# Filter slabs built with a 32-bit AND, and conv input regrouped in pieces of 1088 bytes

### Which function is being tuned?

```python
z = rms_norm(x, g_mix_pre) @ w_in              # columns q | k | v | glu_a | glu_b
u = ga * sigmoid(gb)                           # (tokens, 512)
a = band_attention(q, k, v, rel_bias)          # 8 heads, 9 chunks of 64 keys
c = depthwise_conv(u, w_dw, width=31) + b_dw   # causal, per channel
c = silu(group_layer_norm(c, ln_g, ln_b))      # 8 groups of 64 channels
x = x + rms_norm(concat(rms_norm(a), rms_norm(c)) @ w_out, g_mix_post)
x = x + rms_norm(memory_attention(rms_norm(x)), g_mem_post)
x = x + rms_norm(relu(rms_norm(x) @ w_up) ** 2 @ w_down, g_ffn_post)
```

### Which lines change?

1. **Slabs.** `same` becomes a 32-bit integer tile with all bits set on the diagonal and 0 elsewhere (the host makes -eye(32) as int32), and the slab is written as 32-bit words: `same` AND `wph`, both bf16 values of a pair at a time. The instruction has 9 x 32 x 2 = 576 words instead of 1152 bf16 values. `wph` is read through a bit cast.
2. **Column order.** A pair of columns belongs to one channel, so a slab's 128 columns run (channel, phase) and no longer (phase, channel). `cvo` reads the PSUM bank with a step of 4 floats for it and writes contiguous rows.
3. **Regrouping.** `ustage` becomes one layout (i, o, 136) for all groups, in `mix_flat[:, 1920:4096]`, with room for the 8 columns ahead; the 16 DMAs of `usp` now have one contiguous piece of 544 elements (1088 bytes) for each of 32 partitions. `U` is laid out (c, o). HALO's 16 DMAs are gone: HALO's `ga` writes `uH` (now in the tile `u32`), `ush` copies `uH` to the first 8 columns of `ustage`, a new DVE step `ust` saves the last 8 columns to `uH` for the next group.
4. **Group 0.** Its `usp` needs HALO's u, so it moves behind HALO's `ga`, on DVE and SP. Since `ustage` now reaches 128 elements into `mixT[:, 3, :]`, `ANT` of the last tile waits for `d_u` too. Both cache loads that land in `mixT` (`cmk` and `ck`) go into a function of their own behind the wait for group 0's `d_u`, and the weight loads wk0, wk1 and wv0 are issued ahead of them.
5. **Small.** `same` is loaded by SP; `far` lies in a statistics tile; `TURNS` has its counts raised by one or two where the steps were added or moved, and is else unchanged.

```diff
-    "more": {"d_more": 3, "d_jb": 1},
+    "more": {"d_more": 4, "d_jb": 1},
-    "cc": {"d_wph": 2, "d_ck": 3, "d_cv": 5},
+    "cc": {"d_wph": 1, "d_ck": 3, "d_cv": 5},
+    "ust": {"ut": 1},
...
-        if g >= 1 and g != SAMPLE:
+        if g in (1, 2, 3):
             steps += [("ush", g)]
...
-        if g != SAMPLE:
+        if g in (1, 2):
+            steps += [("ust", g)]
+        if g == HALO:
+            steps += [("ush", 0), ("ust", 0), ("usp", 0)]
+        if g in (1, 2, 3):
             steps += [("usp", g)]
...
-        uH = sbf[1][:, 128:256].rearrange("p (o i a) -> p o i a", o=4, i=4)
+        uH = u32[:].rearrange("p a b -> p (a b)").bitcast(BF16)[:, 0:128].rearrange("p (i o a) -> p i o a", i=4, o=4)
...
-        ustage = lambda g: uH if g == HALO else mixT[:, 4:8, :].rearrange("p o (i a) -> p o i a", i=4)
-        U4 = U[:].rearrange("p (o c) a -> p o c a", o=4)
+        ustage = mix_flat[:, 1920:4096].rearrange("p (i o a) -> p i o a", i=4, o=4)
+        U4 = U[:].rearrange("p (c o) a -> p c (o a)", c=4)
...
             def cv(g, cg):
                 oc, first = cg // 4, cg % 4 * 128
                 pe.wait_ge(*at("d_u", g, i=15))
-                if g == 0:
-                    pe.wait_ge(*at("d_u", HALO, i=15))
...
-                    m = mm(PA.of["cv", g, oc][:, first:first + 128], lhsT=U[:, cg, d:d + 128], rhs=w[:, d, :],
+                    m = mm(PA.of["cv", g, oc][:, first:first + 128], lhsT=U[:, cg % 4 * 4 + oc, d:d + 128], rhs=w[:, d, :],
...
             def ush(g):
-                dve.wait_ge(*at("cv_mm", g - 1, NCG - 1))
-                copy(out=U[:, :, 0:8], in_=U[:, :, 128:136]).then_inc(*up("ush", g))
+                if g == 0:
+                    dve.wait_ge(*at("u", HALO, 3))
+                else:
+                    dve.wait_ge(*at("ut", g - 1))
+                    dve.wait_ge(*at("wo2_ps", g - 1, 3))
+                copy(out=ustage[:, :, :, 0:8], in_=uH).then_inc(*up("ush", g))
+
+            def ust(g):
+                dve.wait_ge(*at("u", g, 3))
+                dve.wait_ge(*at("ush", g))
+                copy(out=uH, in_=ustage[:, :, :, 128:136]).then_inc(*up("ut", g))
...
-                    tt(out=ustage(g)[:, oc], in0=src.rearrange("p (a i) -> p i a", i=4),
+                    to = uH[:, :, oc, :] if g == HALO else ustage[:, :, oc, 8:136]
+                    tt(out=to, in0=src.rearrange("p (a i) -> p i a", i=4),
...
             def ANT(g, pi):
                 nq = rows(g)
                 dve.wait_ge(*at("an_ps", g, pi))
+                if pi == 3:
+                    dve.wait_ge(*at("d_u", g, i=15))
...
-                tt(out=slab[n % 2][:].rearrange("p d (o c) -> p (d o) c", o=4),
-                   in0=same[:].unsqueeze(1).to_broadcast([128, 4 * NSHIFT, 32]),
-                   in1=wph[:, cg, :].unsqueeze(2).to_broadcast([128, 4 * NSHIFT, 32]),
-                   op=ALU.mult).then_inc(*up("slab", g, cg))
+                tt(out=slab[n % 2][:].bitcast(I32).rearrange("p d (c h) -> p d c h", h=2),
+                   in0=same[:].unsqueeze(1).unsqueeze(3).to_broadcast([128, NSHIFT, 32, 2]),
+                   in1=wph[:, cg, :].bitcast(I32).rearrange("p (d h) -> p d h", h=2).unsqueeze(2).to_broadcast(
+                       [128, NSHIFT, 32, 2]), op=ALU.bitwise_and).then_inc(*up("slab", g, cg))
...
-                out = conv_rows(g)[:, :, oc * 128:(oc + 1) * 128].rearrange("p o (g c) -> p g o c", g=4)
-                bias = bdwb[:, oc * 128:(oc + 1) * 128].rearrange("p (g c) -> p g c", g=4)
-                tt(out=out, in0=PA.of["cv", g, oc].rearrange("p (g o c) -> p g o c", g=4, o=4),
-                   in1=bias.unsqueeze(2).to_broadcast([128, 4, 4, 32]), op=ALU.add).then_inc(*up("cv", g, oc))
+                tt(out=conv_rows(g)[:, :, oc * 128:(oc + 1) * 128],
+                   in0=PA.of["cv", g, oc].rearrange("p (c o) -> p o c", o=4),
+                   in1=bdwb[:, oc * 128:(oc + 1) * 128].unsqueeze(1).to_broadcast([128, 4, 128]),
+                   op=ALU.add).then_inc(*up("cv", g, oc))
...
             def usp(g):
 
                 sp.wait_ge(*at("u", g, 3))
+                sp.wait_ge(*at("ush", g))
                 if g >= 1:
-                    sp.wait_ge(*at("ush", g))
-                first, n = (0, 8) if g == HALO else (8, 128)
+                    sp.wait_ge(*at("cv_mm", g - 1, NCG - 1))
                 for i in range(4):
                     for c in range(4):
-                        load(out=U4[32 * i:32 * i + 32, :, c, first:first + n],
-                             in_=ustage(g)[32 * c:32 * c + 32, :, i, :]).then_inc(*up("d_u", g, i=4 * i + c))
+                        load(out=U4[32 * i:32 * i + 32, c, :],
+                             in_=ustage[32 * c:32 * c + 32, i].rearrange("p o a -> p (o a)")).then_inc(*up("d_u", g, i=4 * i + c))
...
-                load(out=same[:], in_=same_d).then_inc(*up("d_wph", i=1))
-                load(out=cmkb, in_=cmk.rearrange("(t p) c -> p t c", p=128)).then_inc(*up("d_ck", i=0))
-                load(out=cub, in_=cconv).then_inc(*up("d_ck", i=1))
-
-                pool.wait_ge(*at("d_u", 0, i=15))
-                load(out=ckb, in_=ck.rearrange("(t p) c -> p t c", p=128)).then_inc(*up("d_ck", i=2))
+                load(out=cub, in_=cconv).then_inc(*up("d_ck", i=0))
                 pool.wait_ge(*at("vrs"))
...
+            def caches_to_transpose():
+
+                pool.wait_ge(*at("d_u", 0, i=15))
+                load(out=cmkb, in_=cmk.rearrange("(t p) c -> p t c", p=128)).then_inc(*up("d_ck", i=1))
+                load(out=ckb, in_=ck.rearrange("(t p) c -> p t c", p=128)).then_inc(*up("d_ck", i=2))
+
             weights(BLOCKS[:NSLOT])
             caches()
-            weights(BLOCKS[NSLOT:])
+            weights(BLOCKS[NSLOT:NSLOT + 3])
+            caches_to_transpose()
+            weights(BLOCKS[NSLOT + 3:])
```

More of the change, by code:

```diff
@@ L7 @@
 F32 = mybir.dt.float32
+I32 = mybir.dt.int32
 BF16 = mybir.dt.bfloat16
@@ L289, in early_steps @@
     steps = in_proj([EARLY])
-    gate = [x for x in steps if x[0] in ("ush", "ga", "usp")]
+    gate = [x for x in steps if x[0] in ("ush", "ga", "ust", "usp")]
     return [x for x in steps if x not in gate] + gate
@@ L300, in main_steps @@
     own, rest = in_proj([0]), in_proj([HALO, SAMPLE])
[L301 to L304 removed]
+    steps += own[:8] + [("more",), ("ebl", 3), ("ebl", 4)] + own[8:12] + [("rows",)] + [("na", SAMPLE, 0, 0)] + own[12:16] + [("nt", SAMPLE, 0, 0)]
+    steps += [("na", HALO, 0, 0)] + own[16:20] + [("jbc",), ("ebd", 3), ("na", HALO, 1, 0)] + own[20:22] + [("nt", HALO, 0, 0)]
+    steps += [("na", HALO, 2, 0)] + own[22:] + [("nt", HALO, 1, 0), ("na", HALO, 3, 0), ("nt", HALO, 2, 0)]
     steps += [("vrs",), ("nt", HALO, 3, 0), ("cc",), ("wdl",)] + rest[:8]
[L306 to L307 removed]
+    steps += [("eb", 3), ("ebd", 4)] + [("lm", "m", mt) for mt in range(2)] + rest[8:23] + [("na", "m", 0, 3)]
+    steps += [("eb", 4), ("ebm",)] + rest[23:28] + [("na", "m", 1, 3), ("nt", "m", 0, 3)] + rest[28:] + [("nt", "m", 1, 3)]
     steps += [("ckT", t) for t in range(4)] + [("cmT", mt) for mt in range(2)] + [("cuT",)]
@@ L537, in named @@
             return name + "_last"
-        if name == "d_u" and key[0] == HALO:
-            return name + "_halo"
         if (step, *key) in EARLY_STEPS:
@@ L673, in build @@
         wph = sb("wph", [128, NCG, 4 * NSHIFT], BF16)
-        same = sb("same", [128, 32], BF16)
-        far = sb("far", [128, 8], F32)
+        same = sb("same", [128, 32], I32)
         lng = sb("lng", [128, 512], F32)
@@ L717, in build @@
         st_c = [sb("st_c%d" % i, [128, 32], F32) for i in range(2)]
+        far = st_c[0][:, 0:8]
         sba = sb("sba", [128, 512], BF16)
@@ L1446, in ebd @@
                 dve.wait_ge(*at("d_eb", jt))
-                tt(out=t, in0=t, in1=far[:].unsqueeze(2).to_broadcast([128, 8, 128]),
+                tt(out=t, in0=t, in1=far.unsqueeze(2).to_broadcast([128, 8, 128]),
                    op=ALU.subtract).then_inc(*up("eb_hi", jt, i=0))
@@ L1531, in u32_ @@
                 n, tail = GROUPS[g].n, nq_tail(g)
+                if g == 3:
+                    dve.wait_ge(*at("ush", g))
                 tt(out=utail(g)[:, oc, :], in0=projected(g).of["ga", g, oc][:, n - tail:n],
@@ L1736, in dn @@
                 tt(out=a, in0=a, in1=PB.of["dn", g, c, half, ti][0:r, :], op=ALU.add).then_inc(*up("acc", g, c, half, ti))
-            part = {"const": const, "jbc": jbc, "vrs": vrs, "ebd": ebd, "ebm": ebm, "na": na, "nt": nt, "mvt": mvt, "v1": v1, "vt": vt, "ush": ush,
+            part = {"const": const, "jbc": jbc, "vrs": vrs, "ebd": ebd, "ebm": ebm, "na": na, "nt": nt, "mvt": mvt, "v1": v1, "vt": vt, "ush": ush, "ust": ust,
                     "q": q, "ga": ga, "u32": u32_, "S": S, "PV": PV, "AN": AN, "ANT": ANT, "cv": cv, "cvo": cvo, "cvs": cvs, "cpA": cpA, "cpB": cpB, "cpC": cpC,
@@ L1756, in more @@
                 load(out=valid[:], in_=valid_d).then_inc(*up("d_more", i=0))
```

(3 more changed lines are left out.)

15 lines of the change are left out of this document (8 added, 7 removed), and 18 rows, old and new, of the table TURNS.

### Where does the old version spend its time?

How to read it: one execution, slowest core, us unless ns; L and a number is a source line. 1 busy time by engine, 2 the same in 40 slices (tenths; PEclk the granted TensorE clock), 3 DMA queues, 4 the chain that set the end, 5 groups by cost and what they waited for, 6 DMA issues and landing times.

```text
span 1264.2 us, 20605 instructions; the slowest of 8 cores (1246.2 to 1264.2 us)
## 1 busy us (share of the span) xinstructions
PE 1077.6 (85%) x6640; PEld 538.8 (43%) x6748; DVE 628.2 (50%) x918; ACT 684.7 (54%) x1519; POOL 102.5 (8%) x153
## 2 busy tenths in 40 slices
PE   3859864679968899999998699999898799999997
PEld 2435532234436434444454344444354344444443
DVE  2454867623718751432559655534468652353113
ACT  3443675456457755553457765654358764536333
POOL 2020000000200000010010101011000000000000
PEclk9959966899978688899999899999899899999999
DMA  9999654593997328549597978989975143357441
GB/s 185 187 144 143 116 130 109 90 226 69 185 226 191 67 79 155 105 84 196 172 175 197 254 157 196 237 179 272 253 250 184 67 150 135 109 199 237 169 153 67
DMA packets 102808, 205.34 MB, mean 162 GB/s; under 512 B 20946, under 2 KB 77184, under 8 KB 91536
## 3 DMA queue, kind: packets, MB, share of 16 engines
q0 software_dynamic: 72176, 148.05, 54.2%
q1 hardware_dynamic: 30528, 55.98, 15.4%
HBM read 211.20 MB, written 49.54 MB: 206 GB/s over the span
## 4 chain that ended last, share of the span: by engine, by line
PE 57%; DMA 11%; DVE 10%; ACT 10%; issue 9%; SPq 1%; ACTq 0%; POOL 0%; DVEq 0%; another core or an unknown queue 0%; POOLq 0%
PE p_PB L852 15%; PE p_PB L1104 12%; PE p_PA L858 10%; PE p_PA L852 10%; DMA s_ring<-w_in 3%; PE p_PA L1104 2%; DMA copies<-s_ring 2%; DMA s_ring<-wdn 2%; DVE s_slab L1585 2%; PE p_PA L972 2%; PE p_PT L915 2%; PE p_PA L1011 1%; ACT s_junk L1159 1%; DMA s_U<-s_mixT 1%; ACT s_P L1259 1%
## 5 line engine op out<-in xcount | busy, mean ns | idle before, releaser
L852 PE MATMUL p_PB<-s_hnB,s_ring 128*128 128x512 bf16 (+1 forms) x1060 | 244.5, 383 | 2.9 <-ACT s_tCB L1392 1.0
L1104 PE MATMUL p_PB<-s_ring,s_hid 128*128 128x512 bf16 x870 | 211.9, 397 | 11.6 <-ACT s_hid L1394 5.2
L852 PEld LDWEIGHTS p_PB<-s_hnB,s_ring 128*128 128x128 bf16 x1088 | 107.2, 100 | 122.6 <-issue 21.8
L1736 DVE TENSOR_TENSOR s_acc<-s_acc,p_PB 128x512 f32<-128x512 f32 x84 | 57.0, 685 | 193.8 <-PE p_PB L1104 193.7
L852 PE MATMUL p_PA<-s_UV,s_ring 128*128 128x512 bf16 x625 | 145.8, 392 | 5.1 <-DMA s_ring<-w_in 2.3
L1392 ACT ACTIVATE s_tCB<-p_PB 128x512 f32<-128x512 f32 (+1 forms) x160 | 82.1, 513 | 110.5 <-PE p_PB L852 105.5
L1104 PEld LDWEIGHTS p_PB<-s_ring,s_hid 128*128 128x128 bf16 x896 | 89.4, 101 | 121.5 <-issue 39.8
L858 PE MATMUL p_PA<-s_ring,s_mixT 128*128 128x512 bf16 x498 | 117.3, 389 | 4.9 <-DVE s_mixT L1677 1.8
L852 PEld LDWEIGHTS p_PA<-s_UV,s_ring 128*128 128x128 bf16 x640 | 63.7, 100 | 84.0 <-issue 20.7
L1585 DVE TENSOR_TENSOR s_slab<-s_same,s_wph 128x1152 bf16<-128x1152 bf16 x64 | 84.5, 1351 | 22.7 <-PE p_PA L1011 22.7
L972 PE MATMUL p_PA<-s_UV,s_KR 128*128 128x256 bf16 x320 | 63.2, 300 | 30.5 <-ACT s_P L1256 14.6
(11 more groups left out here) (245 smaller groups left out, 1420.6 us busy)
## 6 DMA issues: line engine op xcount, KB each, us to landing
s_ring<-copies POOLq DMA_DIRECT2D x60, 1024.0 KB, 6.6
copies<-s_ring POOLq DMA_DIRECT2D x27, 1024.0 KB, 13.6
s_ring<-wup POOLq DMA_DIRECT2D x16, 1024.0 KB, 16.0
s_ring<-wdn POOLq DMA_DIRECT2D x16, 1024.0 KB, 17.9
s_ring<-w_in POOLq DMA_DIRECT2D x10, 1024.0 KB, 17.0
s_xt<-xh SPq DMA_DIRECT2D x16, 512.0 KB, 11.5
y<-s_acc SPq DMA_DIRECT2D x14, 512.0 KB, 4.2
s_gbc<-gpost SPq DMA_DIRECT2D x12, 512.0 KB, 10.7
```

The lines of the kernel that those rows point to most:

```text
L852: m = mm(out[:, 0:n], lhsT=w[:, kc, oc * 128:(oc + 1) * 128], rhs=src[:, kc, c0:c0 + n], start=(kc == 0), stop=(kc == 7))
L1104: m = mm(out[0:r, :], lhsT=hidden(g)[:, (8 * c + kc) % 12, ti * 128:ti * 128 + r], rhs=w[:, kc, :], start=(kc == 0 and (c == 0 or not whol ...
L1736: tt(out=a, in0=a, in1=PB.of["dn", g, c, half, ti][0:r, :], op=ALU.add).then_inc(*up("acc", g, c, half, ti))
```

### How fast was the old version?

| | us |
|---|---|
| median of 3 runs | 1257.43 (1255.61 to 1259.05) |
| the profiled execution | 1265.23 |
| its span, first to last instruction, slowest core (6) | 1264.2 |
| spans of the other cores | 1246.2 to 1258.2 |

### What happened to the run time?

Change in run time: -0.86%.

The changed kernel takes 1245.3 and 1246.7 us, the kernel before 1252.8 to 1259.1 beside it (median 1256.5). The ratio is 0.9914, 95% interval 0.989 to 0.9939, so -10.8 us (7.7 to 13.8). The profiled execution took 1245.26 us. The forecast was 1247.8.

A forecast was written before the change was run, and what follows sets the result against it. Gains had to come from TensorE's idle time in and beside the conv stretches, where VectorE is about as busy or busier. Terms -6 - 1 + 0.5 - 7.1 - 1 + 5 = -9.6 us took 1257.43 to 1247.8, range 1243 to 1252.

The forecast's parts named there:

- Part 1: Slab instruction on VectorE: 576 words take 752 ns instead of 1351, saving 0.60 us each, 9.6 us of VectorE per group.
- Part 2: Slab saving reaching the end: -6 us (3.2 to 9.3) in groups 1 to 3, -1 (0 to 2) in group 0.
- rival a: Slabs give the chain's full 9.3 us and `ckT` does not stall: -18.4 us, 1239; chance 0.17.
- rival b: ACT and TensorE take VectorE's place at once, slabs give 1 us: about -4.6 us, 1252.8; chance 0.14.
- Part 3: `cvo` reading with a step of 4 floats: 0 to 0.39 us slower each, +0.5 us (0 to 1.5) in all.
- Part 4: Regrouping of U in group 1: landing time goes by pieces, so TensorE's wait goes, -7.1 us (0 to -7.1).
- Part 5: Copies `ush` and `ust`: six of 0.2 us each, costing nothing, under 0.5 us if VectorE were full there.
- Part 6: Group 0's order: w_in wait -1 us (0 to -1.4), TensorE stall for ck at `ckT` +5 us (0 to 17).
- The case at the range's end of 0: Start: no stall at `ckT`, 0 us, if U lands by 100 us and the loads share the gap.

### Why was the prediction right in its number, and where not in its steps?

**Part 1, the slab instruction: right.** 752 ns were forecast from the slope of the earlier trace rows, 752 measured. The estimate by the Trainium skill ("VectorE: DVE Perf Modes", the fp32 formula in the section on the TRN2 errata) was 757, and the trace agrees within 5 ns. VectorE's busy time over the span fell by 35.4 us (628.2 to 592.8), of the 38.4 that four groups of 9.6 make.

**Part 2, what of it reaches the end: right as far as the runs can tell.** -6 and -1 were forecast, with +0.5 for `cvo`; the AND alone gave -6.2. Its interval, 2.6 to 9.7 us, leaves out rival a's 9.3 + 1 and rival b's 1 + 1, but no value between them; that the chain's share had to be cut at about two thirds was a guess that came out. The directly ended idle time (6.8 us in the earlier trace rows) did not shrink by 47%: all but 0.5 of it went. And the reason given for the cut, that TensorE was 91% busy in group 1, left out the clock: the earlier trace rows has 0.81 for that stretch, partly from the 0.50 behind the wait for U, partly from the lower clock of core 6.

**Part 3, `cvo`: the term fell away.** 685 ns before and after. I took the step of 4 floats to be what makes `ga` slow (1077 ns); `ga` has it on two sources, one of them in SBUF, `cvo` on one in PSUM, and there it costs nothing. Why `ga` takes 1077 ns is not shown.

**Part 4, regrouping in group 1: right, with less to spare than forecast and one effect left out.** -7.1 was forecast, the first `cv` of group 1 comes 7.0 us earlier, and the 272-byte pieces bring the wait back. The clock of 0.50 behind the wait, worth 1.0 to 2.8 us more, was in no term, though the 18 `cv` matmuls of the earlier trace rows took 2.08 us where those of the earlier trace rows took 1.17. And the DMAs land 5.9 us after their issue and not 3: the last was issued at 359.9 and lands near 366, not 364, when TensorE asks at 367. Cores 0, 3 and 5 still wait 0.2, 0.5 and 1.7 us. The 3 us had no row behind them. The rule of the Trainium skill against the change ("DMA: Bandwidth & Descriptors", Why small descriptors are slow: transfers within SBUF don't suffer) is contradicted here, and the measurement decides: at 34 KB a DMA, 272-byte pieces land in 10.3 us and 1088-byte pieces in 6.1.

**Part 5, `ush` and `ust`: right.** Seven copies of 186 and 196 ns (the forecast counted six), and no wait of TensorE on them.

**Part 6, group 0: both terms missed.** w_in was to gain 1 us; its waits are 2.1 us before and 2.4 us after in the mean of the eight cores, and the first `cv` comes 1.0 us later in the median. Neither the regrouping nor the rows were what it waited for. ck was to cost 5 us; its wait is 0 to 1.9, where 1.3 stood before for another reason. The step that failed is U's landing, taken near 106 from HALO's issue of 12.76 us and its landing of 9.7. The same four times fewer pieces that part 4 counts on were left out of this sum: SP's 16 issues took 10.5 us from 85.9 on, U had landed at 101, ck was issued at 102.0 and landed at 118.4, where 121 was forecast (core 7). The rest of the missing wait comes from the other side: TensorE reached `ckT` at 118.7 there and not at 115. With 272-byte pieces U lands at 107.8 to 110.9 and ck is waited for 2.6 to 5.6 us, which is what I forecast for 1088. The case at the range's end of 0 ("if U lands by 100 and the loads share the gap") is about what happened: U landed at 99.3 to 103.3.

**What no step had: an instruction load in group 1, a stall of 4 to 6.6 us, and 1.1 to 2.8 us more by the clock behind it.** I asked which engine would be next late behind VectorE and named ACT and TensorE, not TensorE's instructions. There was a sign, though not in the rows shown: "L989 <- issue" stood in the waits of cores 1, 2 and 4 with 1.1 to 1.3 us. Core 6, whose chain shows, had no such gap, so its 11.8% of "issue" was something else. The Trainium skill ("Runtime: NRT & Kernel Launch", Instruction fetch mechanics) has instructions refilled in blocks of 16 KB and the cost of crossing one mostly hidden; the block size agrees with the 57 loads of the profile, and that the cost is mostly hidden agrees for 56 of them on core 2. For the one at 386.7 it does not: 4.1 us.

So that -9.6 came near -10.8 is in part luck: the 5 us that I put at the start were lost in group 1 instead. By measured terms: -6.2 (AND), -7.0 (wait for s_U), -1.0 to -2.8 (clock behind that wait), +1 (start), 0 to +0.6 (ck), +5.1 to +7.0 (instruction load and the clock behind it), -5.6 to -9.9 in all, where five of six cores of like clock differ by 6.5 to 9.5. The timed difference, 7.7 to 13.8, is that of the slowest core of each run; what it gains beyond the others the runs don't separate.
